# Two parts of 64 tokens per core instead of one of 128: the first part's experts beside the second half's keys, values and delta rule

## The chip, the cores and the metric

The kernel runs as one launch on all 8 NeuronCores of one Trainium2 chip. The cores don't talk to each other; each works from the same inputs in HBM and writes its own tokens' rows of the output. On a core five engines run side by side: TensorE (PE; PEld are its weight loads), VectorE (DVE), ScalarE (ACT), GpSimd (POOL) and SyncE (SP), which only issues DMAs. They meet through semaphores. Time is the device time of the slowest core in microseconds. Before: median 1082.09 us of 3 runs (1080.6 to 1083.62).

## What is computed

One decoder block over 1024 tokens behind 16 meta tokens, width 1024, all float32. The reference, cut to what matters here:

```python
h = layer_norm(concat(meta, x))
proj = h @ w_in        # pool inputs, q, k, v, z, beta and decay logits, two gates
y_a  = causal_multiscale_pool(xp) @ w_br_pool
q, k, v = silu(causal_depthwise_conv(qkv))          # 4 taps
q, k = l2norm(q), l2norm(k)                         # 8 heads of 128
o = gated_delta_rule_chunked(q, k, v, beta, g)      # chunks of 64, state 128x128 a head:
    # v_new = u_c - w_c @ state; out = q_dec @ state + attn @ v_new
    # state = state * decay + k_dec.T @ v_new       (u_c, w_c: a triangular solve)
y_b = (rms_norm(o) * silu(z)) @ w_br_delta
h = layer_norm(ALPHA * h + (sigmoid(g1) * y_a + sigmoid(g2) * y_b) @ w_out)
# experts: for each of 8 heads two score rows over 128 keys, top 16 of each,
# the best 16 of their sums: 16 of 16384 experts a head, 128 a token
s1, s2 = q1 @ sub_k1.T, q2 @ sub_k2.T
idx, gate = top16(top16(s1) + top16(s2)), softmax(score)
hid = u_tab[idx] . h ;  act = gelu(hid) * gate
h = layer_norm(ALPHA * h + sum(act * v_tab[idx]))
```

The delta rule is a recurrence over the tokens: the output of a chunk needs the state behind all chunks before it, and the state needs keys and values, not queries. The experts, on the other hand, need only a token's own row. A row of u_tab and the row of v_tab of the same expert lie side by side (peer_uv), 8 KB; a core fetches 128 tokens x 128 experts of them, 134 MB.

## The kernel before, in words

The layout of the 8 cores: each core owns 128 tokens of the sequence. It is given the prefix that ends with them, with zeros ahead of it, as 1040 rows (16 meta tokens and 1024 on the last core), 17 chunks of 64, of which the last two are its own. So each core computes keys, values and states for the whole of it, and queries, gates, mix and experts for its own 128 tokens only. No core waits for another.

The program is a row of phases, each with its own on-chip tensors, its own semaphores and, at its end, a barrier of all engines (`Phase`, L83). Within a phase each engine has a block of code written by hand, and the order in it is the order on the engine. The phases, with their times in the profile:

- `embed_norm_phase` (0 to 61.9 us): layer norm of 9 tiles of rows (bias and gain on GpSimd, L300), transposed to columns and split in a high and a low part (hT_hi, hT_lo).
- `keys_values_phase` (61.9 to 251): 16 blocks of 128 channels (8 heads of keys, 8 of values). Each is 96 matmuls of 260 columns (L436), three products hi x hi, lo x hi and hi x lo for float32 precision; ScalarE takes the result out (L452), VectorE convolves with 4 taps over 1040 columns (L509, L511), ScalarE applies SiLU (L459). The next weight block (w_kv, 0.5 MB) is split by a cast on ScalarE (L446) and a subtraction on VectorE (L502). Everything has two buffers.
- `own_phase` (251 to 408): 20 blocks of w_own (pool inputs, q and z) against the window of 144 owned columns (L759), and between them gram products of the keys, decays, and the triangular solve of all chunks: it goes by HBM, where A is stored and read back in skewed 16x16 blocks, solved in rounds on VectorE (L923, L924), and stored again (L692). Then the gates (L785, weights in blocks of 1 MB).
- `delta_phase` (408 to 565): `delta_order` (L949) writes the order of stages of a pair of chunks; the pairs overlap by stage. GpSimd makes the decays and masks (L1035), TensorE transposes (L1086), solves and updates (L1100, L1139), VectorE adds to the state (L1240). While this runs, the delta branch's weights (4 MB of w_branches) are fetched.
- `mix_phase` (565 to 623.5): both branches' products (L1311, L1322), the gated sum, w_out (L1332, 4 MB fetched here), layer norm; the first four w_query blocks are fetched too.
- `experts_phase` (623.5 to 1083.3): 16 query blocks (w_query, 0.5 MB each in 4 buffers, L1467), scores (L1460), the search `best` on VectorE (L1519 to L1555) for a head at a time; then 128 gathers, one for each of 8 x 16 slots, each of 128 rows (one for each token) of 8 KB, issued by GpSimd (L1449) into a ring of 12 rows of tensors. For each slot VectorE forms the dot product (L1562), ScalarE GELU (L1502) for 4 slots together, VectorE the activation (L1571), ScalarE a diagonal matrix of it (L1509), and TensorE adds diagonal x v rows to peer_acc in two products of 512 columns (L1476). A row of the ring is free when its product is done.

## Time and profile before

| | |
|---|---|
| median of 3 runs | 1082.09 us (1080.6 to 1083.62) |
| the profiled execution, slowest core (5) | 1084.99 us, of which the span 1083.3 |
| spans of the 8 cores | 1067.0 to 1083.3 us |
| granted clock, mean | 0.885 to 0.894 |
| busy: PE / DVE / ACT / POOL | 75% / 52% / 21% / 29% |
| DMA | 200.68 MB, mean 185 GB/s; expert rows 134.23 MB of it |

How to read it: busy time is what an engine spends in its own instructions; idle time before an instruction is put down to the instruction, on another engine or a DMA queue, that released it. A line such as "L1476 PE MATMUL out<-in ... x176 | 94.9, 701 | 47.0 <-ACT" says: line 1476 of the kernel, 176 records, 94.9 us busy in all, 701 ns one, 47.0 us idle before them, ended by ScalarE. A float32 matmul is in the trace as two records. In the windows, PEclk is the mean granted TensorE clock (1.00 is 2.4 GHz), the DMA share the mean busy share of the core's 16 DMA engines.

### The profile page before, as it was taken

What the parts mean: (1) busy time and instruction counts of PE and PEld (TensorE: products, weight loads), DVE (VectorE), ACT (ScalarE), POOL (GpSimd) and SP (SyncE); (2) the same over time, 40 slices, a digit from 0 to 9 for tenths busy, and PEclk for the clock granted to TensorE, in tenths of its full rate; (3) what the DMA queues carried; (4) which work ended last, traced back from release to release, by engine and by line L of the source; (5) the groups of instructions that cost most, each with busy time, mean ns of one, the idle gap of its engine ahead of it and who ended that gap; (6) DMA issues with size and microseconds to landing.
All of it is one profiled execution on the core that took longest, in us unless ns stands there. A gap on an engine that the chain in (4) does not pass through costs nothing. (4 is left out here: it accounts for less than half of the span.)

```text
span 1083.3 us, 14215 instructions; the slowest of 8 cores (1067.0 to 1083.3 us)
## 1 busy us (share of the span) xinstructions
PE 807.5 (75%) x5576; PEld 594.8 (55%) x5576; DVE 560.3 (52%) x1162; ACT 231.7 (21%) x499; POOL 310.5 (29%) x292
## 2 busy tenths in 40 slices
PE   1599999997774594899988685576667766666764
PEld 0489999996674584888863385332223322222222
DVE  5835455455474162666652263637465655644444
ACT  2532222222210031233330011312121212121111
POOL 3700000003120004788940031133333333333220
PEclk9999999999896696999999887788888888889897
DMA  6111111114844361111168069999999999999990
GB/s 179 59 42 40 41 57 40 46 53 100 186 138 147 93 208 43 36 39 38 36 242 291 0 224 334 322 300 332 339 338 345 331 341 336 341 339 339 340 332 20
DMA packets 58040, 200.68 MB, mean 185 GB/s; under 512 B 22502, under 2 KB 31334, under 8 KB 40054
## 3 DMA queue, kind: packets, MB, share of 16 engines
q0 software_dynamic: 18432, 134.23, 36.5%
q1 hardware_dynamic: 39542, 65.55, 20.4%
q8 instruction: 45, 0.74, 0.3%
q14 instruction: 21, 0.17, 0.0%
HBM read 194.21 MB, written 5.55 MB: 184 GB/s over the span
## 5 line engine op out<-in xcount | busy, mean ns | idle before, releaser
L1476 PE MATMUL peer_acc<-kT,peer_diag 128*128 128x512 f32 x176 | 94.9, 701 | 47.0 <-ACT peer_diag L1509 47.0
L1476 PE MATMUL peer_acc<-vT,peer_diag 128*128 128x512 f32 x168 | 89.8, 695 | 39.1 <-ACT peer_diag L1509 39.1
L1476 PE MATMUL peer_acc<-peer_rows,peer_diag 128*128 128x512 f32 x160 | 83.9, 685 | 36.5 <-ACT peer_diag L1509 36.5
L1509 ACT ACTIVATE peer_diag<-const_ident,peer_act 128x128 f32<-128x128 f32 x126 | 40.6, 390 | 318.3 <-DVE peer_act L1571 311.6
L1476 PEld LDWEIGHTS peer_acc<-kT,peer_diag 128*128 128x128 f32 x176 | 38.9, 227 | 102.5 <-ACT peer_diag L1509 55.6
L1562 DVE SCALAR_TENSOR_TENSOR vT<-vT,h_own 128x1024 f32<-128x1024 f32 x44 | 53.4, 1224 | 73.2 <-DMA vT<-in_peer_uv,peer_idx 73.1
L1476 PEld LDWEIGHTS peer_acc<-vT,peer_diag 128*128 128x128 f32 x168 | 36.6, 224 | 92.1 <-ACT peer_diag L1509 47.4
L1449 POOL DMA_INDIRECT kT<-in_peer_uv,peer_idx x44 | 46.6, 1060 | 129.2 <-PE peer_acc L1476 112.0
L1562 DVE SCALAR_TENSOR_TENSOR kT<-kT,h_own 128x1024 f32<-128x1024 f32 x44 | 53.3, 1224 | 57.3 <-DMA kT<-in_peer_uv,peer_idx 57.2
L1476 PEld LDWEIGHTS peer_acc<-peer_rows,peer_diag 128*128 128x128 f32 x160 | 34.5, 222 | 85.7 <-ACT peer_diag L1509 44.0
L436 PE MATMUL kv_m<-hT_hi,kv_wl 128*128 128x260 f32 x480 | 77.4, 284 | 0.0
L436 PE MATMUL kv_m<-hT_lo,kv_wh 128*128 128x260 f32 x480 | 77.0, 283 | 0.0
L436 PE MATMUL kv_m<-hT_hi,kv_wh 128*128 128x260 f32 x480 | 77.0, 282 | 0.0
L1562 DVE SCALAR_TENSOR_TENSOR peer_rows<-peer_rows,h_own 128x1024 f32<-128x1024 f32 x40 | 48.6, 1225 | 54.8 <-DMA peer_rows<-in_peer_uv,peer_idx 54.7
L1449 POOL DMA_INDIRECT vT<-in_peer_uv,peer_idx x44 | 46.9, 1066 | 83.8 <-PE peer_acc L1476 80.9
L436 PEld LDWEIGHTS kv_m<-hT_hi,kv_wl 128*128 128x128 f32 x480 | 66.0, 188 | 0.0
L436 PEld LDWEIGHTS kv_m<-hT_hi,kv_wh 128*128 128x128 f32 x480 | 65.8, 189 | 0.1
L511 DVE SCALAR_TENSOR_TENSOR kv_c<-kv_y,kv_taps,kv_c 128x1040 f32<-128x1040 f32 (+1 forms) x57 | 64.5, 1131 | 2.0
L436 PEld LDWEIGHTS kv_m<-hT_lo,kv_wh 128*128 128x128 f32 x480 | 65.4, 188 | 0.0
L1449 POOL DMA_INDIRECT peer_rows<-in_peer_uv,peer_idx x40 | 42.6, 1064 | 71.2 <-PE peer_acc L1476 69.6
L698 POOL MEMSET own_eps<- 128x1 f32 x1 | 0.1, 98 | 193.3 <-POOLq L97 193.3
L759 PE MATMUL own_m<-hT_win,w_own 128*128 128x144 f32 x160 | 31.3, 367 | 27.4 <-DMA w_own<-in_w_own 21.8
(322 smaller groups left out, 1465.2 us busy)
## 6 DMA issues: line engine op xcount, KB each, us to landing
w_kv<-in_w_kv SPq DMA_DIRECT2D x16, 512.0 KB, 3.9
own_wg<-in_w_gates SPq DMA_DIRECT2D x8, 1024.0 KB, 5.5
w_query<-in_w_query SPq DMA_DIRECT2D x16, 512.0 KB, 7.6
w_own<-in_w_own SPq DMA_DIRECT2D x10, 512.0 KB, 6.7
own_w<-in_w_own SPq DMA_DIRECT2D x10, 512.0 KB, 6.7
ln_x<-in_x SPq DMA_DIRECT2D x8, 512.0 KB, 4.3
vT<-in_w_branches SPq DMA_DIRECT2D x1, 4096.0 KB, 20.4
mix_w_out<-in_w_out SPq DMA_DIRECT2D x1, 4096.0 KB, 14.1
```

The lines of the kernel that those rows point to most:

```text
L436: last = nc.tensor.matmul(M[u][:, c, 0:PIECE], w[:, b, :], k[h][:, b, c * PIECE:(c + 1) * PIECE], start=b == 0 and w is WH[u] and h == "hT ...
L511: ins = nc.vector.scalar_tensor_tensor(out=c, in0=y[:, j:j + size], scalar=taps[:, n, j:j + 1], in1=c, op0=ALU.mult, op1=ALU.add)
L698: pool.memset(eps[:], L2_EPS).then_inc(sig["setup"], 1)
L759: last = nc.tensor.matmul(M[n % 2][:, 0:WIN], W[n % BUFS][:, b, :], k["hT_win"][:, b, :], start=b == 0, stop=b == DB - 1)
L1449: nc.gpsimd.indirect_dma_start(ROWS[s % RING], None, io["peer_uv"], bass.IndirectOffsetOnAxis(ap=IDX[:, s:s + 1], axis=0)).then_inc(rows_i ...
L1476: last = nc.tensor.matmul(ACC[:, c, :], DIAG[n % DIAGS][:], ROWS[s % RING][:, D + c * 512:D + (c + 1) * 512], start=n == 0, stop=n == len( ...
L1509: nc.scalar.activation(DIAG[n % DIAGS][:], k["ident"][:], ACT.Copy, scale=ACTV[:, s:s + 1]).then_inc(sig["diag"], 1)
L1562: stt(out=u, in0=u, scalar=1.0, in1=k["h1"][:], op0=ALU.mult, op1=ALU.mult, accum_out=HID[:, s:s + 1]).then_inc(sig["dot"], 1)
```

## The change

Each core still owns 128 tokens, now as two parts of 64: core c's are tokens 64c to 64c + 63 of the first half of the sequence and the same of the second. The phases become: first norm (16 + 512 rows), keys and values of the first half (9 chunks; the second half's rows are normed inside it), owned projections of both parts, delta rule of the first half, mix and queries of part 0, keys and values of the second half (8 chunks), its delta rule, mix and queries of part 1, and the last phase.

Since a part has 64 tokens, two heads stand on the 128 partitions: tokens of an even head on partitions 0 to 63, of the odd one on 64 to 127 (`rows(e)`). A gather now fetches 64 tokens x 2 heads; there are 64 for each part, 128 in all. Products whose stationary tile has 64 columns are issued in pairs, one for each half of the output partitions.

The experts are a class (`Experts`) whose `vector_turn`, `scalar_turn`, `tensor_turn` and `pool_turn` do two slots each. The second half's keys and values phase calls one turn behind each of its 16 blocks, its delta rule 16 more at the stages join32 and weights, the last phase the remaining 32 (part 1). The search is cut in thirds, one in each of the first nine turns. The ring has 5 rows in the keys and values phase and in the delta rule (laid by hand in free places), 13 in the last phase. The casts' low part in the keys and values phases moves from VectorE to GpSimd, one convolution tap to ScalarE, and the solving rounds stand at the end of each half's keys and values phase. Weights for the mix and queries and w_kv are fetched once for each half. The pool branch's product moves to the owned projections.

The diff, cut to its core:

```diff
+ROUNDS = 2
 OWN = SEQ // CORES
+PART = OWN // ROUNDS
 T = N_META + SEQ
-TILES = 1 + SEQ // P
+TA = N_META + SEQ // 2
+TB = SEQ // 2
 HEADS = 8
 HD = 128
 PAIRS = HEADS // 2
 CHUNK = 64
 PAD = CHUNK - N_META
...
+    GRAM_AT = {9: [0, 1], 10: [2, 3], 11: [4]}
+    STORE_AT = {13: [0, 1], 14: [2, 3], 15: [4]}
+    at_block = lambda table, n: [j for j in table.get(n, []) if j < NG]
+    FACTORS_AT = 13
+    ROUNDS_AT = {14: range(1, 8), 15: range(8, BLK)}
+    NORM_AT = {1: 0, 2: 1, 5: 2, 6: 3}
...
+    turns = {}
+    if pr:
+        per_chunk = (pr.PER_PART - NKV) // NCH
+        spots = [i for i, (stage, c) in enumerate(order) if stage in ("join32", "weights")]
+        for j in range(per_chunk * NCH):
+            turns.setdefault(spots[j * len(spots) // (per_chunk * NCH)], []).append(NKV + j)
...
+    BATCH = 2
...
+    def gather(self, pool, upto):
+
+        nc = self.nc
+        while self.issued < min(upto, self.limit):
+            g = self.issued
+            s, r = g % self.PAIR_SLOTS, self.slot[g]
+            if s % self.K == 0:
+                pool.wait_ge(self.sig["idx"], g // self.K + 1)
+            if self.before[g] >= 0:
+                pool.wait_ge(self.sig["used"], self.before[g] + 1)
+            nc.gpsimd.indirect_dma_start(self.rows[r][:], None, self.io["peer_uv"],
+                                         bass.IndirectOffsetOnAxis(ap=self.IDX[:, s:s + 1], axis=0)).then_inc(self.rows_in[r], 16)
+            self.issued += 1
+
+    def pool_turn(self, pool, i):
+        self.gather(pool, self.BATCH * (i + 1) + self.ahead)
...
+    def vector_turn(self, dve, i):
+        nc = self.nc
+        part, local = i // self.PER_PART, i % self.PER_PART
+        for g in range(i * self.BATCH, (i + 1) * self.BATCH):
+            r, s = self.slot[g], g % self.PAIR_SLOTS
+            u = self.rows[r][:, 0:D]
+            dve.wait_ge(self.rows_in[r], 16 * self.nth[g])
+            nc.vector.scalar_tensor_tensor(out=u, in0=u, scalar=1.0, in1=self.k["h1d"][part][:], op0=ALU.mult, op1=ALU.mult,
+                                           accum_out=self.HID[:, s:s + 1]).then_inc(self.sig["dot"], 1)
+        if local < 3 * (PAIRS - 1):
+            self.best(dve, part * PAIRS + 1 + local // 3, local % 3)
+        s = i * self.BATCH % self.PAIR_SLOTS
+        m, at = s // self.K, s % self.K
+        if at == 0:
+            dve.wait_ge(self.sig["exp"], part * PAIRS + m + 1)
+            self.step(dve, nc.vector.reciprocal(self.total[:, m:m + 1], self.total[:, m:m + 1]))
+        dve.wait_ge(self.sig["gelu"], i + 1)
+        mine = slice(s, s + self.BATCH)
+        nc.vector.scalar_tensor_tensor(out=self.ACTV[:, mine], in0=self.GEL[:, mine], scalar=self.total[:, m:m + 1], in1=self.SO[:, m, at:at + self.BATCH],
+                                       op0=ALU.mult, op1=ALU.mult).then_inc(self.sig["act"], 1)
...
+        s = i * self.BATCH % self.PAIR_SLOTS
+        mine = slice(s, s + self.BATCH)
+        act.wait_ge(self.sig["dot"], (i + 1) * self.BATCH)
+        nc.scalar.activation(self.GEL[:, mine], self.HID[:, mine], ACT.Gelu).then_inc(self.sig["gelu"], 1)
+        act.wait_ge(self.sig["act"], i + 1)
+        for g in range(i * self.BATCH, (i + 1) * self.BATCH):
+            if g >= self.DIAGS:
+                act.wait_ge(self.sig["used"], g - self.DIAGS + 1)
+            s = g % self.PAIR_SLOTS
+            nc.scalar.activation(self.DIAG[g % self.DIAGS][:], self.k["token"][:], ACT.Copy, scale=self.ACTV[:, s:s + 1]).then_inc(self.sig["diag"], 1)
...
+        for g in range(i * self.BATCH, (i + 1) * self.BATCH):
+            r, s = self.slot[g], g % self.PAIR_SLOTS
+            pe.wait_ge(self.sig["diag"], g + 1)
+            for e in range(2):
+                last = nc.tensor.matmul(self.ACC[rows(e), :], self.DIAG[g % self.DIAGS][:], self.rows[r][:, D + e * HALF:D + (e + 1) * HALF],
+                                        start=s == 0, stop=s == self.PAIR_SLOTS - 1)
+            last.then_inc(self.sig["used"], 1)
+        self.done_turn = i
+
...
-            for c in range(NH):
-                for h in range(HEADS):
-                    last = mm(YB[:, c, :], oT[:, h, :], WD[:, h, c * 512:(c + 1) * 512], start=h == 0, stop=h == HEADS - 1)
+            pe.wait_ge(sig["oT"], 1)
+            pe.wait_ge(k["w_delta_in"], 16 * HEADS * (part + 1))
+            for h in range(HEADS):
+                for e in range(2):
+                    last = mm(YB[rows(e), :], oT[:, h, :], WD[h][:, e * HALF:(e + 1) * HALF], start=h == 0, stop=h == HEADS - 1)
...
-    RING = 12
...
+        pr = Experts(nc, k, io, fix, pr_scratch)
+        pr.ACC = ctx.enter_context(nc.psum_tensor("acc0", [P, 512], F32))
+        pr.SC = nc.alloc_sbuf_tensor_at("scores_a", [P, PAIRS, 2, N_KEYS], F32, offset=late_at)
+        top = pr.add_rows([row(f"ring{r}", top_at - (r + 1) * 8 * KB, 2 * D) for r in range(4)])
+        lasting = top[0:2] + pr.add_rows([row("ring_parts", late_at + 4 * KB, 2 * D)])
+        shared = pr.add_rows([row(f"ring_h{r}", hT2_at + r * 8 * KB, 2 * D) for r in range(2)])
+
+        used_in_kv = pr.BATCH * (NKV - 1)
+        pr.place(lasting[2:] + top, used_in_kv)
+        pr.place(lasting, len(lasting))
+        pr.limit = len(pr.slot)
+        pr.place(lasting + shared, pr.PAIR_SLOTS - len(pr.slot))
+        pr.ahead = 3
...
+        k["w_kv"] = [nc.alloc_sbuf_tensor_at(f"w_kv_b{u}", [P, DB, P], F32, offset=rest_at + u * 4 * KB) for u in range(2)]
+        mix_phase(nc, k, io, 0, Region(nc, rest_at + 12 * KB, top_at - AHEAD * 4 * KB - rest_at - 12 * KB), pr, pr.ahead)
+
+
+        kv_phase(nc, k, io, 1, Region(nc, rest_at + 8 * KB, top_at - 32 * KB - rest_at - 8 * KB), None, None, pr)
+        pr.limit = len(pr.slot)
+        k["wo_ahead"] = list(range(4))
+        k["w_out"] = [row(f"w_out_b{n}", hT2_at + (16 + 4 * n) * KB) for n in range(4)] + [row(f"w_out_b{n}", rest_at + (n - 4) * 4 * KB) for n in range(4, DB)]
+        k["w_delta"] = [row(f"w_delta_b{h}", kv_at + h // 4 * A_CHUNKS * KV + h % 4 * 4 * KB) for h in range(HEADS)]
+        delta_phase(nc, k, io, 1, Region(nc, rest_at, top_at - 16 * KB - rest_at), pr)
+
+        pr.ahead = 5
+        more = [row(f"ring_kv{r}", kv_at + r * 8 * KB, 2 * D) for r in range(4)] + [row(f"ring_g{r}", hT2_at + (16 + r * 8) * KB, 2 * D) for r in range(2)]
+        more += [row(f"ring_r{r}", top_at - (3 + r) * 8 * KB, 2 * D) for r in range(2)]
+        pr.place(lasting + shared, pr.ahead)
+        pr.place(lasting + shared + pr.add_rows(more), pr.PAIR_SLOTS - pr.ahead)
+        pr.limit = len(pr.slot)
+        pr.SC = nc.alloc_sbuf_tensor_at("scores_b", [P, PAIRS, 2, N_KEYS], F32, offset=late_at + 20 * KB)
+        mix_phase(nc, k, io, 1, Region(nc, rest_at + 16 * KB, top_at - 16 * KB - rest_at - 16 * KB), pr, pr.ahead)
+        pr.ahead = len(lasting + shared) + len(more) - 2
+        experts_phase(nc, k, io, Region(nc, rest_at, 32 * KB), pr)
 
...
-    a["w_query"] = blocks(peer_wq[0])
+    a["w_query"] = blocks(peer_wq[0], 4 * P)
```

TensorE in the keys and values, before: L436 is the product of one block, kv_wh and kv_wl the weights' high and low part.

```order
L436 MATMUL kv_m<-hT_hi,kv_wh 128x260 x4
L436 MATMUL kv_m<-hT_lo,kv_wh 128x260 x4
L436 MATMUL kv_m<-hT_hi,kv_wl 128x260 x4
L436 MATMUL kv_m<-hT_hi,kv_wh 128x260 x4
L436 MATMUL kv_m<-hT_lo,kv_wh 128x260 x4
L436 MATMUL kv_m<-hT_hi,kv_wl 128x260 x4
```

TensorE after, at the same place of the second half: L639 is the product, L1655 the expert rows' product (ring_parts and ring_4385 are rows of the ring).

```order
L639 MATMUL kvb_m<-hT_hi,kvb_wh_4779 128x512
L639 MATMUL kvb_m<-hT_lo,kvb_wh_4779 128x512
L639 MATMUL kvb_m<-hT_hi,kvb_wl_4781 128x512
L1655 MATMUL acc<-ring_parts,px_diag_4366 64x512 x2
L1655 MATMUL acc<-ring_4385,px_diag_4367 64x512 x2
L639 MATMUL kvb_m<-hT_hi,kvb_wh_4778 128x512
L639 MATMUL kvb_m<-hT_lo,kvb_wh_4778 128x512
L639 MATMUL kvb_m<-hT_hi,kvb_wl_4780 128x512
```

The four pieces of 260 columns have become one of 512, and four expert products of 512 columns with a 64-column diagonal stand behind each block.

ScalarE in the keys and values, before: take, SiLU in two pieces, cast.

```order
L452 COPY kv_y<-kv_m 128x1040
L458 ACT_TABLE_LOAD
L458 ACTIVATE kT<-kv_c 128x16
L459 ACTIVATE kT<-kv_c 128x16x64
L446 CAST kv_wh<-w_kv 128x1024
L452 COPY kv_y<-kv_m 128x1040
```

ScalarE after, in the second half: halo, take, first tap, cast, SiLU (L692), then the expert turn: GELU (L1635) and two diagonals (L1641).

```order
L682 COPY kvb_y_4782<-carry 128x3
L669 COPY kvb_y_4782<-kvb_m 128x512
L672 ACTIVATE kvb_c_4784<-kvb_m,kvb_taps 128x512
L662 CAST kvb_wh_4778<-w_kv_b_4392 128x1024
L692 ACT_TABLE_LOAD
L692 ACTIVATE kT<-kvb_c_4784 128x8x64
L1635 ACT_TABLE_LOAD
L1635 ACTIVATE px_gelu<-px_hid 128x2
L1641 ACTIVATE px_diag_4366<-const_token,px_act 128x64
L1641 ACTIVATE px_diag_4367<-const_token,px_act 128x64
L682 COPY kvb_y_4783<-carry 128x3
```

Behind the block's own work stand a GELU and two diagonals, and a table load ahead of SiLU and of GELU in each block.

GpSimd in the delta rule, before: L1035 makes decays, scaled keys and masks.

```order
L1035 TENSOR_TENSOR delta_state_decayed<-delta_state,chunk_decay 128x1024 x2
L1035 TENSOR_TENSOR delta_z_decay<-delta_zt,be 128x512 x2
L1035 TENSOR_TENSOR delta_k_scaled<-delta_k_rows,ks 128x512 x2
L1035 TENSOR_TENSOR delta_m<-delta_a,const_between 128x512 x4
L1035 TENSOR_TENSOR delta_state_decayed<-delta_state,chunk_decay 128x1024 x2
```

GpSimd after, in the second half: L1253 is the same work, L1544 are gathers of expert rows.

```order
L1253 TENSOR_TENSOR db_state_decayed<-state,chunk_decay 128x1024
L1544 DMA ring_h_4390<-in_peer_uv,px_idx 128x2048
L1544 DMA ring_h_4391<-in_peer_uv,px_idx 128x2048
L1544 DMA ring_parts<-in_peer_uv,px_idx 128x2048
L1544 DMA ring_4385<-in_peer_uv,px_idx 128x2048
L1253 TENSOR_TENSOR db_state_decayed<-state,chunk_decay 128x1024
L1253 TENSOR_TENSOR db_z_decay_6630<-db_zt_6614,be 128x512
L1253 TENSOR_TENSOR db_z_decay_6631<-db_zt_6615,be 128x512
L1253 TENSOR_TENSOR db_k_scaled_6638<-db_k_rows_6636,ks 128x512
L1544 DMA ring_4386<-in_peer_uv,px_idx 128x2048
L1544 DMA ring_h_4390<-in_peer_uv,px_idx 128x2048
```

Between the decays and masks of the chunks stand two or four gathers, each with its wait for a free row of the ring.

## Rows read from the trace of the kernel before

**Rows 1.** Busy us by stretch, core 5: start:end, length, PE, PEld, DVE, ACT, POOL, clock, DMA.

```profile
0.00:61.90 61.90, 24.27 (x144) 19.26 (x144) 42.15 (x73) 24.00 (x34) 31.88 (x39) 1.00 0.35 104
61.90:251.00 189.10, 189.03 (x1626) 188.35 (x1627) 96.16 (x107) 54.22 (x73) 0.90 (x5) 1.00 0.15 46
251.00:408.00 157.00, 109.21 (x789) 95.52 (x787) 74.30 (x157) 29.74 (x75) 22.91 (x28) 0.83 0.59 151
408.00:565.00 157.00, 131.23 (x2124) 121.08 (x2124) 93.22 (x162) 43.87 (x88) 118.32 (x91) 0.93 0.21 71
565.00:623.50 58.50, 43.49 (x104) 20.15 (x104) 14.05 (x19) 4.87 (x7) 0.00 (x0) 0.86 0.42 144
623.50:686.00 62.50, 42.02 (x288) 40.38 (x288) 28.14 (x104) 11.49 (x39) 12.44 (x13) 0.77 0.87 286
686.00:1058.00 372.00, 254.84 (x480) 104.45 (x480) 201.76 (x527) 59.85 (x174) 124.05 (x116) 0.85 0.98 333
1058.00:1083.30 25.30, 13.43 (x24) 5.56 (x24) 10.50 (x16) 3.66 (x9) 0.00 (x0) 0.71 0.05 21
```

**Rows 2.** Chain of waits: start us, length us, what.

```profile
660.97 17.05 DMA w_query<-in_w_query
992.53 15.03 DMA kT<-in_peer_uv,peer_idx
```

**Rows 3.** Groups by line, keys and values: columns as in the page's part 5.

```profile
L436 PE MATMUL kv_m<-hT_hi,kv_wl 128*128 128x260 f32 x480 | 77.4, 284 | 0.0
L511 DVE SCALAR_TENSOR_TENSOR kv_c<-kv_y,kv_taps,kv_c 128x1040 f32<-128x1040 f32 (+1 forms) x57 | 64.5, 1131 | 2.0
L446 ACT CAST kv_wh<-w_kv 128x1024 fp32r<-128x1024 f32 x16 | 16.5, 1033 | 1.2 <-PEq L97 1.2
```

**Rows 4.** Timeline, end of the owned projections: start us, us, engine, line, operation.

```profile
393.90 1.33 DVE L924 TENSOR_REDUCE own_z_blocks<-own_row_products 128x75 f32<-128x1125 f32 x1
396.36 11.83 SPq L692 DMA_DIRECT2D z_skewed<-own_z_blocks  x20
```

**Rows 5.** Timeline of TensorE: a projection block and the delta branch's product.

```profile
303.86 2.23 PE L759 MATMUL own_m<-hT_win,w_own 128*128 128x144 f32 x16
...
577.09 14.00 PE L1322 MATMUL mix_yb<-vT,mix_oT 128*128 128x512 f32 x32 [1.38 <-DVE mix_oT L1354]
```

**Rows 6.** Groups by line, delta rule: a 64-column and a 128-column tile.

```profile
L1100 PE MATMUL delta_v_new_sum<-delta_state,delta_wT 128*64 128x128 f32 x272 | 18.5, 275 | 6.4 <-DVE delta_state L1240 6.4
L1139 PE MATMUL delta_bx<-delta_z_decay,delta_k_rows 128*128 128x128 f32 x136 | 18.8, 284 | 0.0
```

**Rows 7.** Timeline of TensorE: first transposes of two neighbouring chunk pairs.

```profile
506.61 0.60 PE L1086 MATMUL delta_bx<-const_ident,kT 128*128 128x128 f32 x4
...
521.99 0.60 PE L1086 MATMUL delta_bx<-const_ident,kT 128*128 128x128 f32 x4
```

**Rows 8.** Groups by line, experts: one dot product, one gather's issue.

```profile
L1562 DVE SCALAR_TENSOR_TENSOR kT<-kT,h_own 128x1024 f32<-128x1024 f32 x44 | 53.3, 1224 | 57.3 <-DMA kT<-in_peer_uv,peer_idx 57.2
L1449 POOL DMA_INDIRECT kT<-in_peer_uv,peer_idx x44 | 46.6, 1060 | 129.2 <-PE peer_acc L1476 112.0 <-DVE peer_idx L1555 16.2 <-issue 1.1
```

**Rows 9.** Timeline of VectorE: begin and end of one head pair's search.

```profile
639.91 0.29 DVE L1519 MAX8 peer_v<-peer_scores 128x8 f32<-128x128 f32 x1
...
649.33 0.17 DVE L1555 SCALAR_TENSOR_TENSOR peer_idx<-peer_sel 128x16 uint32<-128x16 f32 x1
```

**Rows 10.** Timeline of ScalarE: a table load between a copy and an exponential.

```profile
681.86 0.27 ACT L1494 COPY peer_scores<-peer_sp 128x128 f32<-128x128 f32 x1 [0.46 <-PE peer_sp L1460]
682.14 1.28 ACT L1483 ACT_TABLE_LOAD   x1
683.44 0.31 ACT L1483 ACTIVATE peer_score<-peer_score,peer_top 128x16 f32<-128x16 f32 x1
```

**Rows 11.** The page's DMA issues: KB each, median us from issue to landing.

```profile
w_kv<-in_w_kv SPq DMA_DIRECT2D x16, 512.0 KB, 3.9
w_query<-in_w_query SPq DMA_DIRECT2D x16, 512.0 KB, 7.6
```

1934 lines of the change are left out of this document (1111 added, 823 removed).

## The prediction, made before the changed kernel was run

> **What bounds the kernel now.** I read the busy times in eight stretches first (one per stage), because a mean over the span mixes stages with different limits [rows 1]. The reader is to see two kinds of stage. In the keys and values (61.9 to 251 us) TensorE is busy 189.03 of 189.10 us while the DMA share is 0.15. In the experts (686 to 1058 us) the DMA share is 0.98 at 333 GB/s while TensorE has 254.84 of 372 us and GpSimd, VectorE and ScalarE less. The delta rule (408 to 565 us) uses 0.21 of the DMA and, with TensorE at 131.23 of 157 us and VectorE at 93.22, is a chain between engines. So the expert fetch, which is a pure DMA stage, stands behind stages that leave DMA idle. Second the chain of waits, which says the same of the experts: its long pieces are arrivals of expert rows, as 15.03 us from 992.53 on, and, ahead of them, 17.05 us for a piece of w_query [rows 2]. Then the groups by line for durations.
>
> An expert gather moves 128 rows of 8 KB, 1.05 MB; at 333 GB/s [rows 1] that is 3.15 us, and I use 3.11 (339 GB/s, as most slices of the page have). 128 gathers are 398 us: the floor of the last stage now.
>
> **The change part by part**, as the times of the new stages. The sum is made against the profiled execution: span 1083.3 us, 1.7 us around it, 1084.99 in all, 2.9 us above the median of 1082.09.
>
> *First norm, 50 us.* Six tiles of the prefix instead of nine. VectorE is busy 42.15 us for nine [rows 1], 4.7 a tile, so 61.9 − 3 × 4.6 = 48, and 2 for the rows fetched by part.
>
> *Keys and values of the first half, 139.* 16 blocks of 528 columns instead of 1040: 189.1/16 = 11.8 us a block becomes 5.9, 94 in all. On top come what stood elsewhere or had cover: the start 4, logits, decays, gram products and transposes about 15 of TensorE, stalls 3 (the convolution's VectorE work per block halves too, 4 × 1.13/2 = 2.3 us [rows 3], the cast of ScalarE, 1.03 [rows 3], and a take half that long stay below 5.9). The solving rounds and the stores of the skewed blocks, 1.33 for the reduction and 11.83 us of SyncE's issue for 20 stores [rows 4], are no longer beside the owned projections but at the stage's end: 12 + 7 for half the stores; 4.5 for the barrier. That is 94 + 4 + 15 + 3 + 12 + 7 + 4.5 = 139.
>
> *Owned projections, 106.* 20 blocks of 16 matmuls; one takes 2.23 us of TensorE [rows 5]; windows of 160 columns instead of 144 give 2.5, and 0.1 for some at a lower clock: 52. Start 9, gates 28 (unchanged), the pool branch 7 (moved here from the mix), copying the parts apart by DMA 5 and the barrier 5. Before, the stage took 157 because gram, decays and rounds were in it.
>
> *Delta rule, first half, 92.* Two chunks take 15.34 to 15.38 us, read from one pair's first transpose to the next, as 506.61 and 521.99 [rows 7]. 9 chunks: 19.3 before the first steady pair, 3 × 15.34, and 26 for the last chunk and the output: 92. A single VV bank would cost a little; I take none, since TensorE's part of a pair is not the whole pitch.
>
> *Mixes, 73 and 76.* One mix of 128 tokens takes 58.5 us, and queries and scores until the fetch is steady 62.5: 121 [rows 1]. Now each is done twice for 64 tokens. Bytes don't halve: per part 4 MB w_delta, 4 MB w_out and 8 MB w_query, 17 MB, at 286 GB/s [rows 1] 58 us. Matmuls do: stationary tiles of 64 columns go in pairs to the two column halves of the array. The row for that is the delta rule's product with 64-column tiles: 18.5/136 = 0.136 us for a product in its two halves, against 18.8/68 = 0.276 for a full-width one (each product has two records) [rows 6]. So YB falls from 14.00 us, 0.875 for each of its 16 products [rows 5], to about 7.5. I put 66 us of work and loads, 4 of barrier and 3 for a lower clock after idle (0.77 granted at 623 to 686 [rows 1]): 73; the second waits also for its first gathers, 76. Together 28 us more than the 121 of before. TensorE at full width would make each column-halved product twice as dear; that bound is rival two.
>
> *Keys and values of the second half with 16 expert turns, 200.* By TensorE alone this would be 94 + 10. But the turn puts a serial chain through ScalarE and VectorE into every block: take and first tap 1.2 us, three taps 1.7, two dots of 1.22 [rows 8], a third of the top-16 search b, the activations 0.2, two diagonals 0.6, and about 1 for the semaphores between: 7.1 + b. A search takes 9.6 us, from its first maximum at 639.91 to its index at 649.33 [rows 9]; in thirds 1.7, 1.7, 6.2. Nine blocks: 9 × 7.1 + 3 × 9.6 = 93. Then two blocks with gram work at 15, five at about 8: 70. Start 11, tail with the rounds and stores 19, barrier 4, clock 3: 93 + 70 + 11 + 19 + 4 + 3 = 200. The 33 gathers need 33 × 3.11 = 103 us of DMA beside it and are covered.
>
> In that chain ScalarE alternates SiLU and GELU, so each block has two table loads, some three. The rows: a load takes 1.28 us; it starts at 682.14, 0.01 us behind the copy's end, and the exponential at 683.44, 0.02 us behind the load's [rows 10]. ScalarE's sum in a block is then 0.5 + 0.2 + 0.5 + 1.0 + 0.5 + 0.25 + 0.6 + 2 × 1.28 = 6.1 us, inside the 7.1, and the loads stand while VectorE works: no term. The Trainium skill's "ScalarE: Activation LUTs", What ACT_TABLE_LOAD costs, puts a switch at about 2.66 us, of which 1.38 us is a drain. By that page ScalarE would need 8.9 us a block and set the pitch: 16 × 1.8 = 29 us more here. The rows show no such gap on either side of the load, so my sum goes by them.
>
> *Delta rule of the second half with 16 turns, 133.* A pair of chunks is 15.34; VectorE is already busy 93.22/157 = 0.59 of it, 9.1 us. Four turns add 4 × (2 × 1.22 + 0.22) = 10.7. If all were hidden a pair would be 19.8 (VectorE's sum), if all were serial 15.3 + 4 × 3.9 = 31; I take 28, near the serial end, since the turns stand at the joins and not in gaps. 10 + 3 × 28 + 23 + 14 for starts and ends = 131, and 2. The 31 gathers need 96 us. They are issued from GpSimd, in whose row there is a wait until a ring row is free: the decays behind it wait too. Price of one gather's issue 1.06 us [rows 8], 31 × 1.06 = 33 of GpSimd, which is busy 118.32 of 157 [rows 1], for 8 of 17 chunks 56: sum 89, below 133.
>
> *Last stage, 199.* 5 gathers of the second part are made in the mix, 59 remain: 59 × 3.11 = 183.5. Start 2, and behind the last arrival 14 (25.3 after 1058 less the arrivals in it, halved products): 199. Before, the experts took 460 from the mix's end (623.5) to the span's.
>
> Sum: 50 + 139 + 106 + 92 + 73 + 200 + 133 + 76 + 199 = 1068. Stage against stage: norm 62 to 50, −12; keys, values and owned projections 346 to 139 + 106 + 200, +99; delta rule 157 to 225, +68; mixes and queries 121 to 149, +28; the fetch 397 to 199, −198. That is −15 on 1083. With 1.7 around the span and 2.9 off for the profiled execution: **1067 us**, 1.4% faster.
>
> **The rivals.** One: *turns overlap.* The chains are not serial; the second kv stage then goes by the sum of ScalarE, about 6.1 a block, and the delta rule by the DMA (96 + start and end 18 = 114): 200 − 25 and 133 − 15 = 40 less, **1030**. For it: before, VectorE and ScalarE run ahead with two buffers; against: each turn's GELU waits for its dots and VectorE waits for the GELU.
>
> Two: *column halves don't overlap in these shapes.* Every 512-column product of a 64-column tile then costs 0.875 us, and a pair twice what I put: YB, MX and queries of both parts +58 (7.5 + 7.5 + 14 each), and the slots in the two stages that carry turns +20, so **1145**. Against: the row of 0.136 [rows 6]. The Trainium skill's "TensorEngine Tiling (Array Packing)", Theoretical Speedup, allows up to twice for tiles of up to 64, and its Key Properties say that changing the mode drains the engine. The delta rule has both kinds in turn, and the 6.4 us idle before its 64-column tiles are put down to VectorE [rows 6], so I add nothing.
>
> Three, the one on the slower side: *small and weight transfers queue behind gathers.* In the stages where a gather stands, the DMA share is 0.87 to 0.98 and a piece of w_query landed 7.6 us after its issue against 3.9 for a like piece of w_kv [rows 11]; one was waited for 17.05 us [rows 2]. The second kv stage loads 16 such blocks, then gathers and stores thousands of small skewed rows; the delta rule loads chunks; the mixes load 17 MB. If each of these waits behind 2 or 3 gathers (6 to 9 us) where the buffers hold one block: 5 loads × 4 in kv, 8 in the delta rule, 10 in mix 1: about 38, **1105**. It decides from about 16 us on, where the gain is gone. For it: the ring puts up to five gathers, 15 us of DMA, ahead of a load; against: w_kv blocks are issued two blocks (15 us) early.
>
> Four: *no overlap*, a ring of five rows empties each time and gathers and turns follow each other: about 120 + 103 in the second kv stage and 80 + 96 in its delta rule, 399 instead of 333, **1133**.
>
> **How the numbers follow.** Forecast 0.42 (its own range 1048 to 1084: the delta pair at 20 or 31 is −24 or +9, the kv cycle ±1 us a block is ±16, mixes ±10), rival one 0.20, two 0.07, three 0.28, four 0.03. Under 1025 lies 0.07 and over 1115 0.13. A measurement of this kernel can tell about 0.3% from no change, 3 us. Faster: 0.36 of the forecast, and 0.20: 0.56. Same: 0.04 of the forecast, 0.04 of rival three: 0.08. Slower: 0.02 + 0.24 + 0.07 + 0.03 = 0.36.
>
> **What would show it.** In the profile after: kv blocks of the first half at 5.9 us; blocks of the second half at 9, 9, 13 us and then 8, with TensorE about two thirds busy; a delta pair at 28; the last stage at DMA share 0.98 and 185 us; mixes at 70 to 80; YB products 7.5 us. Wrong if kv blocks in the second half stand at 6 to 7 (rival one), if halved products take 14 us (two), or if TensorE or ScalarE wait there for w_kv, chunks or instructions by over 16 us together (three).

## The result: 10% slower, and the profile after

The changed kernel takes 1191.93 us (median of 4 runs, 1190.34 to 1192.8) against 1082.86 for the kernel before (4 runs): a ratio of 1.1013 with a 95% interval of 1.0987 to 1.1039. Forecast were 1067 us and a range of 1025 to 1115; both the sign and the range were missed. The profiled core is again core 5, with a span of 1191.1 us against 1083.3; the eight cores lie between 1174.1 and 1191.1 us. In some executions the cores of one die show a lower granted clock and take a few per cent longer; here both dies stand at 0.81, and the times given below are of executions without it.

The busy shares on the page after; before they were 75%, 52%, 21% and 29% for PE, DVE, ACT and POOL:

```profile
PE 753.2 (63%) x5334; PEld 509.2 (43%) x5334; DVE 626.6 (53%) x1274; ACT 351.7 (30%) x708; POOL 418.0 (35%) x342
```

No engine is near full over the span, so the stages decide. Busy times of core 5 in the new stages, columns as in [rows 1]: stretch, its length, busy time (and count) of PE, PEld, DVE, ACT and POOL, granted clock, DMA share, GB/s:

```profile
50.30:226.90 176.60, 121.17 (x1020) 114.29 (x1020) 112.82 (x159) 84.74 (x144) 69.18 (x45) 0.87 0.27 74
226.90:321.60 94.70, 86.52 (x505) 76.42 (x505) 17.70 (x53) 19.95 (x55) 1.30 (x4) 0.97 0.73 231
321.60:421.30 99.70, 75.18 (x1130) 66.99 (x1130) 49.77 (x86) 23.95 (x48) 64.89 (x52) 0.90 0.30 95
421.30:486.00 64.70, 43.01 (x246) 20.54 (x247) 17.09 (x61) 9.63 (x22) 3.42 (x4) 0.83 0.72 249
486.00:715.80 229.80, 154.25 (x726) 94.63 (x727) 157.73 (x337) 117.00 (x195) 92.65 (x61) 0.83 0.56 181
715.80:913.70 197.90, 118.14 (x1130) 83.05 (x1130) 108.13 (x158) 32.65 (x91) 91.08 (x75) 0.77 0.57 205
913.70:974.10 60.40, 40.99 (x246) 19.74 (x246) 16.89 (x60) 9.63 (x21) 0.00 (x0) 0.87 0.61 217
974.10:1191.10 217.00, 99.20 (x260) 22.20 (x260) 118.84 (x312) 38.45 (x113) 69.43 (x64) 0.67 0.91 314
```

The reader is to see that TensorE, which had 189.03 of 189.10 us in the keys and values of before [rows 1], has 121.17 of 176.60 and 154.25 of 229.80 in the two halves: a stage that was bound by one full engine has become two in which no engine is full. The same work in two pieces, by forecast and measured:

| stage | forecast | after | before |
|---|---|---|---|
| first norm | 50 | 50.3 | 61.9 |
| keys and values, first half | 139 | 176.6 | |
| owned projections | 106 | 94.7 | |
| keys and values, second half, 16 turns | 200 | 229.8 | 346.1 for the three |
| delta rule, first half | 92 | 99.7 | |
| delta rule, second half, 16 turns | 133 | 197.9 | 157 for the two |
| mixes | 73 + 76 | 64.7 + 60.4 | 121, with queries |
| last stage (fetch) | 199 | 217.0 | 397.3 |

The fetch gives back 180 us and the norm 12; keys, values and projections take 155 more, the delta rule 141 more. Two terms carry the miss of 123 us: the second delta rule (+65) and the first keys and values (+38); then come the second keys and values (+30) and the last stage (+18), against −28 in the projections, mixes and first delta rule together (−11, −24, +8).

The chain of waits of the kernel after (start, us, what) shows the last stage to be what it was before, a row of arrivals, as in [rows 2]:

```profile
976.74 9.07 DMA out_bias<-in_ln_b
...
1031.70 29.55 DMA ring_r<-in_peer_uv,px_idx
...
1102.73 33.46 DMA ring_g<-in_peer_uv,px_idx
...
1175.89 1.25 DVE ring_r L1613 x2
```

The last row arrives at 1175.9; 15 us of work stand behind it.

### The profile page after: what moved, and what is told of

It reads as the page before. It is cut to its first block and busy times, and to the rows that moved or that the text cites. A ratio compares the mean times of both kernels' runs of the same rounds, so it can differ in the third digit from the quotient of the medians.

```text
span 1191.1 us, 14194 instructions; the slowest of 8 cores (1174.1 to 1191.1 us)
## 1 busy us (share of the span) xinstructions
PE 753.2 (63%) x5334; PEld 509.2 (43%) x5334; DVE 626.6 (53%) x1274; ACT 351.7 (30%) x708; POOL 418.0 (35%) x342
## 5 line engine op out<-in xcount | busy, mean ns | idle before, releaser
L803 DVE SCALAR_TENSOR_TENSOR kvb_c<-kvb_y,kvb_taps,kvb_c 128x512 f32<-128x512 f32 (+1 forms) x51 | 62.9, 1234 | 58.7 <-ACT kvb_c L672 57.5
L1635 ACT ACTIVATE px_gelu<-px_hid 128x2 f32<-128x2 f32 x64 | 13.0, 204 | 254.9 <-DVE ring L1613 78.8
L526 POOL TENSOR_TENSOR kvb_wl<-w_kv_b,kvb_wh 128x1024 fp32r<-128x1024 f32 x16 | 43.8, 2740 | 103.6 <-ACT kvb_wh L662 103.6
L1613 DVE SCALAR_TENSOR_TENSOR ring<-ring,h1d 128x1024 f32<-128x1024 f32 x48 | 67.5, 1424 | 22.7 <-DMA ring<-in_peer_uv,px_idx 22.6
L803 DVE SCALAR_TENSOR_TENSOR kva_c<-kva_y,kva_taps,kva_c 128x528 f32<-128x528 f32 (+1 forms) x51 | 65.1, 1279 | 25.5 <-ACT kva_c L672 24.2
L1655 PE MATMUL acc<-ring,px_diag 128*64 128x512 f32 x152 | 48.2, 747 | 44.9 <-ACT px_diag L1641 44.9
L1544 POOL DMA_INDIRECT ring<-in_peer_uv,px_idx x48 | 54.5, 1136 | 61.9 <-PE acc L1655 31.2
L1544 POOL DMA_INDIRECT ring_h<-in_peer_uv,px_idx x23 | 24.3, 1055 | 130.4 <-POOLq L115 80.6
L1641 ACT ACTIVATE px_diag<-const_token,px_act 128x64 f32<-128x64 f32 x128 | 37.6, 341 | 65.3 <-DVE px_act L1624 65.3
L639 PE MATMUL kva_m<-hT_hi,kva_wh 128*128 128x264 f32 x240 | 52.4, 301 | 0.0
L639 PE MATMUL kva_m<-hT_lo,kva_wh 128*128 128x264 f32 x240 | 50.3, 292 | 0.0
L639 PE MATMUL kvb_m<-hT_hi,kvb_wh 128*128 128x512 f32 x120 | 50.3, 419 | 0.0
L639 PE MATMUL kva_m<-hT_hi,kva_wl 128*128 128x264 f32 x240 | 50.2, 291 | 0.0
L639 PE MATMUL kvb_m<-hT_lo,kvb_wh 128*128 128x512 f32 x120 | 48.0, 400 | 0.0
L639 PE MATMUL kvb_m<-hT_hi,kvb_wl 128*128 128x512 f32 x120 | 47.3, 394 | 0.0
L1544 POOL DMA_INDIRECT ring_parts<-in_peer_uv,px_idx x18 | 20.1, 1119 | 60.7 <-DVE px_idx L1598 48.9
L639 PEld LDWEIGHTS kva_m<-hT_hi,kva_wh 128*128 128x128 f32 x240 | 39.2, 196 | 1.9 <-issue 1.4
L1655 PEld LDWEIGHTS acc<-ring,px_diag 128*64 128x64 f32 x152 | 11.0, 160 | 66.2 <-ACT px_diag L1641 52.5
```

The costliest lines, as they stand in the source:

```text
L526: nc.gpsimd.tensor_tensor(WL[n % 2][:], W[n % 2][:], WH[n % 2][:].bitcast(F32), ALU.subtract).then_inc(sig["wl"], 1)
L639: last = nc.tensor.matmul(M[u][:, c, 0:piece], w[:, b, :], h[:, b, c * piece:(c + 1) * piece], start=b == 0 and w is WH[u] and h is hi, st ...
L803: ins = stt(out=c, in0=y[:, j:j + width], scalar=taps[:, n, j:j + 1], in1=c, op0=ALU.mult, op1=ALU.add)
L1544: nc.gpsimd.indirect_dma_start(self.rows[r][:], None, self.io["peer_uv"], bass.IndirectOffsetOnAxis(ap=self.IDX[:, s:s + 1], axis=0)).then ...
L1613: nc.vector.scalar_tensor_tensor(out=u, in0=u, scalar=1.0, in1=self.k["h1d"][part][:], op0=ALU.mult, op1=ALU.mult, accum_out=self.HID[:, s ...
L1635: nc.scalar.activation(self.GEL[:, mine], self.HID[:, mine], ACT.Gelu).then_inc(self.sig["gelu"], 1)
```

## The experiments

What had to be told apart: what the halving costs by itself, what the turns cost by themselves, and, within the turns, rows that arrive late, the place where turns stand, the handshake between engines, and work that got slower because another engine runs beside it. Ratios are to the kernel before, run on the same chip; the kernel before took 1081.7 to 1089.7 us on these chips, so absolute times of two experiments can differ by 0.7% for the chip alone. Stage times are core 5's, in the order first keys and values, second keys and values, second delta rule (176.6, 229.8, 197.9 in the changed kernel). Core 5 has the longest second delta rule of the eight cores of the changed kernel; their medians are 176.3, 227.6 and 190.1 us (181.2 to 197.9 in the last). A gain in that stage read from core 5 is thus some 8 us too high, and the median over the cores stands beside it where it matters.

**The changed kernel without its first part's experts.** All 64 gathers of part 0, their searches and turns are left out, and so that part's expert term of the output.

```diff
-        kv_phase(nc, k, io, 1, Region(...), None, None, pr)
+        kv_phase(nc, k, io, 1, Region(...), None, None)
-        delta_phase(nc, k, io, 1, Region(nc, rest_at, top_at - 16 * KB - rest_at), pr)
+        delta_phase(nc, k, io, 1, Region(nc, rest_at, top_at - 16 * KB - rest_at))
```

> The changed kernel without the experts of part 0: their searches, gathers, turns and products are left out, so half of the output lacks its experts; everything else stands. It gives the bare length of the two stages that carried turns. Turn theory (the turns are a serial chain and set both stages): keys and values of the second half 228 to about 150 us, its delta rule 201 to about 92 us, the whole about 1000 us. Rival (the stages are long because of the clock, the barrier and the weights, and turns are mostly beside them): 228 to about 190 and 201 to about 160, the whole about 1110.

Measured: 1014.62 us, ratio 0.9355 (0.9247 to 0.9462), span of core 5 995.8. Its windows, columns as above, for the first and second keys and values, the second delta rule and the last stage:

```profile
48.10:223.00 174.90, 120.00 (x1020) 113.64 (x1020) 112.59 (x159) 84.67 (x144) 69.72 (x45) 0.87 0.27 75
...
479.60:624.10 144.50, 109.71 (x606) 85.59 (x607) 88.24 (x129) 68.48 (x114) 56.16 (x31) 0.92 0.26 70
624.10:713.30 89.20, 67.17 (x994) 60.05 (x994) 43.63 (x76) 21.38 (x42) 55.26 (x44) 0.90 0.27 91
...
776.40:995.80 219.40, 100.77 (x260) 22.21 (x260) 118.88 (x312) 38.44 (x113) 72.63 (x64) 0.65 0.91 311
```

This is the account of the whole case. By core 5 the 16 turns cost 229.8 − 144.5 = 85 us in the keys and values and 197.9 − 89.2 = 109 in the delta rule, 194 together; what they hide, by the prediction's price, is 64 gathers × 3.11 = 199. The overlap is worth about 4 us. By the medians of the eight cores (1182.5 us in the changed kernel, 1000.4 here) the turns cost 182 and the overlap is worth 17; these runs don't tell it closer, but it is small either way. And the two halves by themselves cost: 995.8 + 199 = 1195 for a kernel of two halves with no overlap, against 1083.3, or +111, and +123 by the medians (1000.4 + 199 against 1076.3). The +111 are norm −14, keys, values and projections +66, delta rule +35, mixes +4, and +21 for the fetch, whose last 64 gathers take 219.4 us with start and end.

**The low part of w_kv on VectorE again**, where the kernel before has it.

```diff
 def lo_part(n):
-    pool.wait_ge(sig["wh"], n + 1)
-    nc.gpsimd.tensor_tensor(WL[n % 2][:], W[n % 2][:], WH[n % 2][:].bitcast(F32), ALU.subtract)...
+    dve.wait_ge(sig["wh"], n + 1)
+    tt(WL[n % 2][:], W[n % 2][:], WH[n % 2][:].bitcast(F32), ALU.subtract)...
```

> The changed kernel with one edit: the low part of each weight block is made on VectorE again, not on GpSimd, in both keys and values stages. Port theory: VectorE's two-input instructions stand still while a two-input instruction of GpSimd runs, so the three taps of a block took 4.3 us and not 1.7; without GpSimd's 2.8 us beside them they take about 1.8, and VectorE gets 1.23 us for the low part. The first stage falls from 173 to about 150 us, the second from 228 to about 205, the whole by about 45 us to 1145. Rival, the taps are slow by themselves in their new shape (512 and 528 columns, the first tap from ScalarE): they stay at 4.3 us, VectorE has 1.23 us more a block, both stages get 0 to 20 us longer, the whole 1190 to 1230.

Measured: 1173.9 us, 1.0815 (1.074 to 1.089); stages 164.0, 222.1, 189.9. Groups by form (count, busy us, mean ns, idle before and its releaser), first of the changed kernel:

```profile
L803 DVE SCALAR_TENSOR_TENSOR kva_c<-kva_y,kva_taps,kva_c 128x528 f32<-128x528 f32 x45 | 62.3, 1384 | 25.3 <-ACT kva_c L672 24.2
L803 DVE SCALAR_TENSOR_TENSOR kvb_c<-kvb_y,kvb_taps,kvb_c 128x512 f32<-128x512 f32 x45 | 60.0, 1334 | 58.6 <-ACT kvb_c L672 57.5
L526 POOL TENSOR_TENSOR kvb_wl<-w_kv_b,kvb_wh 128x1024 fp32r<-128x1024 f32 x16 | 43.8, 2740 | 103.6 <-ACT kvb_wh L662 103.6
```

and of this experiment:

```profile
L795 DVE SCALAR_TENSOR_TENSOR kvb_c<-kvb_y,kvb_taps,kvb_c 128x512 f32<-128x512 f32 x45 | 33.8, 752 | 32.8 <-ACT kvb_c L664 31.7
L855 DVE TENSOR_TENSOR kvb_wl<-w_kv_b,kvb_wh 128x1024 fp32r<-128x1024 f32 x16 | 21.6, 1351 | 35.0 <-ACT kvb_wh L654 35.0
```

A tap of 512 columns takes 752 ns instead of 1334 once GpSimd no longer works beside it. The rows of the changed kernel show where the mean comes from. VectorE and GpSimd around 128 us (start, us, engine, line, what, idle before):

```profile
128.34 4.38 DVE L803 SCALAR_TENSOR_TENSOR kva_c<-kva_y,kva_taps,kva_c 128x528 f32<-128x528 f32 x3 [2.25 <-ACT kva_c L672]
129.35 2.81 POOL L526 TENSOR_TENSOR kva_wl<-w_kv_a,kva_wh 128x1024 fp32r<-128x1024 f32 x1 [6.48 <-ACT kva_wh L662]
```

Three taps take 4.38 us where one meets GpSimd's 2.81, and 2.38 where none does (at 100.31). The loss is a wait: one tap stands until GpSimd is through. In the second half 32 of the 45 taps take 0.75 us and 13 take 2.73 to 2.94, with nothing between. In both halves it is about 0.6 us for each of 45 taps, 26 us; the stages gained 13 and 8, less than expected: VectorE now does the 1.35 us itself, and one wait for w_kv of 15.0 us appeared in the second stage.

**The taps accumulate in PSUM**, so that no tap reads two operands from SBUF; GpSimd keeps the low part.

```diff
-nc.scalar.mul(pieces(C[u][:]), banks(u), taps[:, n, TAPS - 1:TAPS])
+nc.scalar.mul(banks(u), banks(u), taps[:, n, TAPS - 1:TAPS])
 ...
-stt(out=c, in0=y[:, j:j + width], scalar=taps[:, n, j:j + 1], in1=c, ...)
+stt(out=by(c) if j == TAPS - 2 else acc, in0=by(y[:, j:j + width]), scalar=taps[:, n, j:j + 1], in1=acc, ...)
```

> The changed kernel with one edit: the convolution adds up in PSUM and not in SBUF, so that each tap on VectorE reads one input from SBUF and one from PSUM; GpSimd still makes the low part beside it. Port theory in its narrow form (the two engines exclude each other only where VectorE's instruction has two inputs in SBUF): the taps fall from 1.33 to about 0.65 us each although GpSimd's instruction runs at the same time, the first stage from 177 to about 155 us, the second from 230 to about 205, the whole by 35 to 45 us. Wide form (VectorE stands still beside GpSimd whatever it reads): the taps stay at 1.3 us and the whole within 8 us of 1192. Rival without a port (the taps are slow by their shape): the same as the wide form, and e1's fall to 0.75 to 0.9 us speaks against it already.

Measured: 1172.01 us, 1.0744 (1.0691 to 1.0798); stages 163.7, 216.9, 191.6, span 1156.5. VectorE and GpSimd at 566 us of this experiment:

```profile
566.16 1.55 DVE L812 SCALAR_TENSOR_TENSOR kvb_m<-kvb_y,kvb_taps,kvb_m 128x512 f32<-128x512 f32 x2 [2.04 <-ACT kvb_m L673]
567.10 2.40 POOL L526 TENSOR_TENSOR kvb_wl<-w_kv_b,kvb_wh 128x1024 fp32r<-128x1024 f32 x1 [2.76 <-ACT kvb_wh L662]
567.75 0.75 DVE L812 SCALAR_TENSOR_TENSOR kvb_c<-kvb_y,kvb_taps,kvb_m 128x512 f32<-128x512 f32 x1
```

Here the last tap starts 0.65 us into GpSimd's instruction and takes 0.75 us all the same; GpSimd's fell from 2740 to 2390 ns on the mean. This is a wait for something that both engines share on their way to SBUF, and it goes away with the second SBUF operand. It is the rule of the Trainium skill's "SBUF — State Buffer", SBUF: two separate sides: VectorE and GpSimd share a port pair as an exclusive lock that is held for the whole instruction, and only instructions of certain kinds on VectorE, those that read two operands from SBUF among them, need it. The rows above agree (0.75 against 2.73 to 2.94 us for one tap). It speaks against this change, and the prediction did not weigh it.

**The same edit in the kernel before**: low part on GpSimd, all else untouched.

```diff
-            lo_part(0)
-            lo_part(1)
...
+            for n in range(N):
+                pool.wait_ge(sig["wh"], n + 1)
+                nc.gpsimd.tensor_tensor(WL[n % 2][:], W[n % 2][:], WH[n % 2][:].bitcast(F32), ALU.subtract)...
```

> The kernel of before with one part of the change alone: the low part of the weight blocks is made on GpSimd and no longer on VectorE. Port theory: the taps that meet GpSimd's 2.4 us are blocked for it, so the mean of the 1040-column taps rises from 1.13 to about 1.5 us or more, but a block of 11.8 us of TensorE has room for it (VectorE is busy 96 of 189 us there): the stage stays within 3 us of 189 and the whole within 0.5 percent of before. If the move costs by itself (the later low part makes TensorE wait), the stage gets over 5 us longer.

Measured: 1090.17 us, 1.0017 (0.9994 to 1.004), the keys and values 195.0 us instead of 194.2 (both counted to the first instruction behind the stage's barrier, at 256.1 us in the kernel before, and not to 251 as in [rows 1]). The groups of this experiment:

```profile
L511 DVE SCALAR_TENSOR_TENSOR kv_c<-kv_y,kv_taps,kv_c 128x1040 f32<-128x1040 f32 x45 | 58.6, 1302 | 1.6
L403 POOL TENSOR_TENSOR kv_wl<-w_kv,kv_wh 128x1024 fp32r<-128x1024 f32 x16 | 38.2, 2388 | 138.8 <-ACT kv_wh L450 138.8
```

In the kernel before the taps of 1040 columns read the same, 45 of them with a mean of 1302 ns, so the expected 1.5 us a tap did not come. In the kernel before, ScalarE casts w_kv behind the SiLU, so GpSimd is through (109.05 to 111.4 us) before the taps start (113.59). In the changed kernel the cast stands ahead of the SiLU, and GpSimd's instruction falls into the taps. So the loss hangs on what meets in time, not on the move to GpSimd alone; that the order on ScalarE sets it is read from the two traces, and no run changed that order alone.

**The turns of the delta rule apart**: one at every second stage of the chains instead of two together at the joins.

```diff
-        spots = [i for i, (stage, c) in enumerate(order) if stage in ("join32", "weights")]
+        spots = [i for i, (stage, c) in enumerate(order) if stage in ("mul32", "mul64", "join64", "take") and (c - c0) % 2]
```

> The changed kernel with another place for the turns in the second half's delta rule: one each behind mul32, mul64, join64 and take of a pair's second chunk, where they were two by two behind join32 and weights of both chunks. Order theory (the engines' queues stand still behind two turns in a row): a pair falls from 45 to about 36 us, the stage from 201 to about 170, the whole by about 30 us. Ring theory (the stage is as long as it takes five rows of the ring to come back for the next gathers): four rows are in use at a time less, but 8 gathers a pair still need each row's full round, so a pair stays within 3 us of 45 and the whole within 10 us of 1192.

Measured: 1169.01 us, 1.0818 (1.0724 to 1.0913); stages 176.6, 226.2, 165.4. 32 us come back in the stage that the edit touches, 23 by the medians of the cores (190.1 to 167.2).

**Seven ring rows instead of five** beside the second half, in memory that w_out's first blocks held.

```diff
+        free = pr.add_rows([row(f"ring_g{r}", hT2_at + (16 + r * 8) * KB, 2 * D) for r in range(2)])
-        pr.place(lasting + shared, pr.PAIR_SLOTS - len(pr.slot))
+        pr.place(lasting + shared + free, pr.PAIR_SLOTS - len(pr.slot))
-        k["wo_ahead"] = list(range(4))
+        k["wo_ahead"] = []
```

> The changed kernel with a ring of 7 rows and not 5 in the second half's delta rule, 5 gathers ahead of the turn and not 3; the two rows lie where four blocks of w_out were fetched ahead, which are now fetched in the mix. Ring theory: with two more rows under way the waits for expert rows (37 us of VectorE in that stage) go, a pair falls from 45 to about 36 us, the stage from 201 to about 165, and the mix of part 1 gets 5 to 10 us longer: the whole about 1165. Order theory: the rows are there in time, but the turns stand in the engines' queues as before: the stage within 8 us of 201, the whole 1190 to 1200.

Measured: 1168.41 us, 1.0778 (1.0693 to 1.0863); stages 176.1, 227.0, 163.8. 34 us back in the delta rule, 26 by the medians (190.1 to 163.9), and 3 in the keys and values.

**Rows that are already there.** In the first part only the first use of each ring row is fetched; later slots use the old rows, so they compute with the wrong experts, at the same work.

```diff
+            self.real.append(not (g < self.PAIR_SLOTS and last[r] >= 0))
 ...
+            if not self.real[g]:
+                self.issued += 1
+                continue
```

> The changed kernel, where the gathers of part 0 are left out but for the first one into each of its 7 ring rows; all of its dots, GELUs, diagonals and products are still made, on rows that lie there (so the first half of the output is not the reference's). No turn waits for DMA or for a free row. Ring theory (in the second half's delta rule the round of a ring row through gather, dot and product is what the turns wait for): that stage falls from 198 to about 135 us. Order theory (the turns wait for each other in the engines' queues): it stays above 175. For the keys and values stage both expect little, since VectorE waited 4 us for rows there: 230 to about 225; if it falls under 215, the gathers cost it something else (loads behind them, GpSimd's issue beside VectorE).

Measured: 1151.13 and 1152.13 us, 1.0569 (1.0518 to 1.0619); stages 177.2, 220.0, 151.0. So rows that come late cost 47 us in the delta rule and 10 in the keys and values, 37 and 7 by the medians. In the changed kernel it looks thus. One expert round trip in the delta rule, by start, us, engine:

```profile
783.90 0.94 POOL L1544 DMA_INDIRECT ring_parts<-in_peer_uv,px_idx  x1 [1.39 <-PE acc L1655]
...
787.89 1.23 DVE L1613 SCALAR_TENSOR_TENSOR ring_h<-ring_h,h1d 128x1024 f32<-128x1024 f32 x1 [4.31 <-DMA ring_h<-in_peer_uv,px_idx]
...
789.16 0.20 ACT L1635 ACTIVATE px_gelu<-px_hid 128x2 f32<-128x2 f32 x1 [6.43 <-DVE ring_h L1613]
789.39 0.22 DVE L1624 SCALAR_TENSOR_TENSOR px_act<-px_gelu,px_total,px_score 128x2 f32<-128x2 f32 x1 [0.27 <-ACT px_gelu L1635]
789.65 0.59 ACT L1641 ACTIVATE px_diag<-const_token,px_act 128x64 f32<-128x64 f32 x2 [0.29 <-DVE px_act L1624]
...
796.58 1.08 PE L1655 MATMUL acc<-ring,px_diag 128*64 128x512 f32 x4
797.95 1.66 POOL L1544 DMA_INDIRECT ring<-in_peer_uv,px_idx  x1 [0.27 <-PE acc L1655]
```

The diagonals are ready at 790.24, TensorE comes to the product at 796.58, behind chunk work, and the row that this frees is asked for at 797.95. With five rows in the ring the next dot waits for a row whose gather could not start. And while VectorE or GpSimd waits for its turn, the chunk's work behind it waits too: idle time of TensorE and GpSimd from 712 to 913 us (total, count, longest), of which the first two stand before a product of the chunk and a gather,

```profile
PE db_bx L1309 <- ACT db_wT L1411: 33.0, 3, 11.1
...
POOL ring_h L1544 <- PE acc L1655: 28.7, 5, 12.1
POOL ring L1544 <- PE acc L1655: 23.2, 6, 12.2
```

**Both: rows there, and turns apart.**

```diff
+            if not self.real[g]:
+                self.issued += 1
+                continue
-        ... if stage in ("join32", "weights")]
+        ... if stage in ("mul32", "mul64", "join64", "take") and (c - c0) % 2]
```

> e3 and e6 together: the turns of the second half's delta rule apart, and on rows that lie there (one gather into each ring row, the others left out). Two causes theory (the round of a ring row and the place of the turns each cost their own): the stage, 198 us in the changed kernel, 165 with turns apart and 151 with rows that lie there, falls to about 120. One cause theory (apart helps only since it gives the rows time): it stays within 5 us of 151.

Measured: 1136.59 us, 1.0427 (1.037 to 1.0484); stages 176.2, 221.5, 137.6. Placing is worth 13 us where rows are there and 32 where they are late (15 and 23 by the medians): late rows and turns at the joins partly are one cost.

**And without the handshake**: the GELU, the activations and the diagonals of a turn are made one and two turns later, TensorE's products three later, so that no engine has to wait for another within a turn. The rows are there and the turns apart, as in the experiment before.

```diff
 def vector_turn(self, dve, i):
+    if local >= 2:
+        self.activate(dve, i - 2)
     self.dots(dve, i)
 def tensor_turn(self, pe, i):
+    if i % self.PER_PART >= 3:
+        self.use(pe, i - 3)
```

> e10 with the turn drawn apart in time: turn i makes its dots, the GELU of turn i-1, the activations and diagonals of turn i-2 and the products of turn i-3, so that no engine waits inside a turn for what another does in the same turn. Handshake theory (a turn costs what its round VectorE, ScalarE, VectorE, ScalarE, TensorE takes, because the engines stand in their queues for it): the second half's delta rule falls by 15 us or more against e10, towards the bare 89 plus VectorE's own 43, and its keys and values stage from 220 to under 195. Rival (it is the engines' own sums of work): both within 6 us of e10.

Measured: 1113.45 us in a single run, 2.2% above the kernel before (1089.7 us on this chip), and with no interval; stages 179.0, 196.2, 137.2. The two second stages of the kernel with the handshake, columns as above:

```profile
485.35:706.83 221.48, 150.61 (x726) 92.71 (x726) 159.29 (x337) 116.77 (x195) 59.94 (x33) 0.85 0.19 55
706.83:844.41 137.58, 104.45 (x1130) 69.47 (x1130) 99.45 (x158) 32.05 (x90) 72.83 (x46) 0.85 0.21 70
```

and without:

```profile
487.56:683.75 196.19, 145.57 (x710) 93.81 (x710) 152.94 (x335) 111.76 (x188) 54.89 (x33) 0.86 0.23 62
683.75:820.99 137.24, 106.00 (x1146) 71.32 (x1146) 100.64 (x160) 33.65 (x96) 74.50 (x46) 0.86 0.23 77
```

The chain VectorE to ScalarE to VectorE to ScalarE costs 25 us in the keys and values, 1.6 a turn (the two last products of that stage, 16 records of TensorE, move into the next one), and nothing in the delta rule, where 15 us or more were expected. The eight cores agree: 219.8 to 222.5 us with the handshake in the keys and values, 196.1 to 197.6 without. What remains, 196.2 − 144.5 = 52 and 137.2 − 89.2 = 48 us, goes with the turns' own work on the engines, which was not tested further: VectorE's busy time grows by 65 and 57 us over the kernel without turns.

**The search behind the dots of its turn** instead of ahead.

```diff
-        if local < 3 * (PAIRS - 1):
-            self.best(dve, part * PAIRS + 1 + local // 3, local % 3)
         s = i * self.BATCH
 ...
+        if local < 3 * (PAIRS - 1):
+            self.best(dve, part * PAIRS + 1 + local // 3, local % 3)
```

> The changed kernel with one edit: in a turn, VectorE makes the activations as soon as the GELU is there and runs its third of the search behind them, no longer between the dots and the activations. Serial chain theory (a block of the second half is 7.1 us plus the search's third, plus 2.5 for the blocked taps): the third goes out of the chain, while VectorE's own sum of a block stays, so nine blocks save about 1.5 us each with a short third and 3 to 4 with the long one, about 20 us of the 230 of this stage; the whole about 1172. Rival (VectorE's sum of work sets the block, so its order is of no matter): the stage within 5 us of 230, the whole within 8 us of 1192. The delta rule, which has no search, stays within 3 us of 198 in both.

Measured: 1190.87 us, 1.0926 (1.0884 to 1.0968); stages 178.4, 223.7, 191.2. 6 us come back in the second keys and values (3 by the medians) instead of 20: the search isn't waited for through the chain, it stands in VectorE's sum of 157.73 us [the windows above], wherever it is put. The 191.2 is no gain, since the median of the cores is 191.1 here and 190.1 in the changed kernel.

**Four edits at once** (low part on VectorE, turns apart, seven rows, search last) **and, second, the same with SiLU in place of GELU**, which changes the values but not the work, so that ScalarE needs no table load between them.

```diff
-nc.scalar.activation(self.GEL[:, mine], self.HID[:, mine], ACT.Gelu)
+nc.scalar.activation(self.GEL[:, mine], self.HID[:, mine], ACT.Silu)
```

> Four edits together on the changed kernel: the low part on VectorE (e1), turns apart (e3), ring of 7 rows (e4), search behind the activations (e5). If what they take away are different waits they add up: 1192 less 18, 23, 23 and 20 is about 1108, with the second half's delta rule at about 140 us and its keys and values at about 200. If turns apart and a longer ring cure the same wait, the delta rule stays at 155 to 165 and the whole at about 1130. Neither expects it below the kernel of before (1082).

> The four edits of e8, and SiLU in the place of GELU in the turns, so that ScalarE needs no other table between a block's SiLU and its turn (the values of the experts are other ones). In e8 ScalarE is busy without a gap in plain blocks of the second half: 8.7 us with three table loads of 1.28. Table theory: 1 to 2 loads a block go, blocks of 8.7 to 10.3 us fall by 1.3 to 2.5 each, the stage from 212 to 180 to 190 us, the whole by 20 to 30 us. If a switch cost 2.66 us, twice as much would go. Rival (VectorE and TensorE are right behind ScalarE): the stage falls by less than 8 us.

Measured: 1146.98 us, 1.0538 (1.0494 to 1.0583), and 1146.5 us, 1.0537 (1.0463 to 1.061). The four edits don't add up to the 1108 us of one expectation, nor come to the 1130 of the other. The second delta rule is 170.8 us, no shorter than with the turns apart or the seven rows alone (165.4 and 163.8), so these two seem to cure one wait; and TensorE waits 17.7 us for chunks from HBM there, where it waited 9.0 in the changed kernel. Why it does was not tried. The second keys and values of the first

```profile
475.00:687.00 212.00, 145.36 (x726) 92.77 (x725) 152.02 (x353) 116.75 (x195) 47.12 (x44) 0.86 0.59 196
```

and of the second:

```profile
475.00:685.00 210.00, 148.06 (x727) 93.56 (x726) 150.32 (x353) 86.81 (x172) 45.55 (x44) 0.85 0.61 198
```

23 loads fewer take 29.9 us off ScalarE's busy time, 1.30 us each, and 2 us off the stage, where 20 to 30 off the whole were expected if the loads stood in the chain: they stand beside it. ScalarE in the changed kernel, around a GELU:

```profile
598.58 1.28 ACT L709 ACT_TABLE_LOAD   x1
599.88 0.60 ACT L709 ACTIVATE kvb_e<-kvb_xb 128x512 f32<-128x512 f32 x1
600.49 1.28 ACT L1635 ACT_TABLE_LOAD   x1
601.79 0.20 ACT L1635 ACTIVATE px_gelu<-px_hid 128x2 f32<-128x2 f32 x1
```

**Taps in PSUM, turns apart and seven rows together.**

```diff
-stt(out=c, in0=y[:, j:j + width], scalar=taps[:, n, j:j + 1], in1=c, ...)
+stt(out=by(c) if j == TAPS - 2 else acc, ..., in1=acc, ...)
-        ... if stage in ("join32", "weights")]
+        ... if stage in ("mul32", "mul64", "join64", "take") and (c - c0) % 2]
-        pr.place(lasting + shared, pr.PAIR_SLOTS - len(pr.slot))
+        pr.place(lasting + shared + free, pr.PAIR_SLOTS - len(pr.slot))
```

> The changed kernel with the taps added up in PSUM (e7), turns apart (e3) and a ring of 7 rows (e4), the whole output made. e8 had the low part on VectorE and the search last instead of the first, and its ratio to the kernel before was 1.054. Both theories of the port expect the keys and values of the two halves at 164 and 217 us as in e7, the delta rule of the second at 155 to 170: ratio 1.045 to 1.06. None expects it below 1.

Measured: 1154.95 us, 1.0607 (1.0573 to 1.0642); stages 161.6, 216.5, 167.3. No better than the four edits, and again no shorter a delta rule than with one of its two edits alone.

**No first part, taps in PSUM**: the cheapest two halves to which turns could be added.

```diff
-        kv_phase(nc, k, io, 1, Region(...), None, None, pr)
+        kv_phase(nc, k, io, 1, Region(...), None, None)
-stt(out=c, in0=y[:, j:j + width], scalar=taps[:, n, j:j + 1], in1=c, ...)
+stt(out=by(c) if j == TAPS - 2 else acc, ..., in1=acc, ...)
```

> e2 (the experts of part 0 left out) with the taps added up in PSUM (e7): what the port costs in the two keys and values stages when no turn stands in them. If the blocked taps lie on the chain of a block (cast, low part, products, take, taps) also without turns, both stages lose 8 to 15 us: 175 to about 162 and 144 to about 133. If only the turns made them matter, the second stays within 4 us of 144, and the loss in e1 and e7 belongs to the turns.

Measured: 983.71 us, 0.9036 (0.8977 to 0.9096), stages 165.2, 133.8, 88.2, span 976.4. The taps' wait for GpSimd costs 10 us in each keys-and-values stage without turns too. From this kernel on, the 32 turns may cost (1083.3 − 976.4)/32 = 3.3 us each, all told, to break even. The cheapest seen cost 52/16 = 3.2 and 48/16 = 3.0, and those with the rows in place and nothing fetched. So no kernel of these beats the one before; 107 − 100 = some 7 us would be left for one that has all of it right, by this sum and by no run.

## Why the prediction was wrong, by its own steps

*First keys and values, 139 forecast, 176.6 measured.* The step that failed is the pitch of a block, "11.8 us a block becomes 5.9", and within it "the convolution's VectorE work per block halves too, 4 × 1.13/2 = 2.3 us [rows 3]". The 1.13 us is a mean over several forms; the taps of 1040 columns alone take 1302 ns, in the kernel before as in the group above. And three taps took 4.3 to 4.4 us beside GpSimd, not 1.7. From the first block's take at 65.8 us to the fifteenth's at 199.1 a block comes every 9.5 us on the mean, and every 8.2 with the taps in PSUM. With the low part on VectorE the stage falls to 164.0, with the taps in PSUM to 161.6 and 163.7, so some 13 to 15 of the 38 us are this. Some of the rest is seen but not tried alone: TensorE waits for normed tiles,

```profile
PE kva_xa L580 <- DVE kva_h L826: 15.3, 3, 7.0
```

three waits of 15.3 us together (longest 7.0); the first block is taken 15.4 us after the stage's start instead of about 10, and the tail is 28 to 31 us instead of 23.5. Together about 25 us above what was forecast for them; that they are costs of their own was only argued.

*Second keys and values, 200 forecast, 229.8 measured.* The step "7.1 + b" for a serial turn has the right shape: no table-load term, a chain through ScalarE and VectorE, searches in VectorE's sum. Its size was off. The taps were 1.7 us for three in it and are 4.0 on the mean (3 × 1.334), and blocks with a turn and a short third of a search come every 10.4 to 12.3 us instead of 8.8. Rows that come late, 10 us, stood nowhere in the sum (the 33 gathers "are covered").

*Second delta rule, 133 forecast, 197.9 measured*, the largest miss. The step that failed is "I take 28, near the serial end" for a pair of chunks. A pair from its first transpose to the next, on TensorE of the changed kernel:

```profile
771.25 1.12 PE L1309 MATMUL db_bx<-const_ident,kT 128*128 128x128 f32 x4 [11.12 <-ACT db_wT L1411]
...
816.41 0.90 PE L1309 MATMUL db_bx<-const_ident,kT 128*128 128x128 f32 x3 [10.74 <-ACT db_wT L1411]
```

45.2 us, above the 31 that the prediction held for fully serial, since that bound counted the engines' work and no arrival. The resident rows gave 151.0, and with the turns apart 137.6, close to the 133: the forecast was that of a kernel whose rows are always there and whose turns don't stand at the joins. GpSimd's sum was priced at "89, below 133" and is 91.08; what its rows show is not the sum but the order, since it waits for a free row (28.7 and 23.2 us above) with masks and decays behind it. The wait passes to VectorE through the shared port as well:

```profile
806.92 4.91 POOL L1253 TENSOR_TENSOR db_m<-db_a,const_between 128x512 f32<-128x512 f32 x4
...
811.79 1.89 POOL L1253 TENSOR_TENSOR db_state_decayed<-state,chunk_decay 128x1024 f32<-128x1024 f32 x1
...
808.03 6.73 DVE L1613 SCALAR_TENSOR_TENSOR ring<-ring,h1d 128x1024 f32<-128x1024 f32 x1 [4.99 <-DMA ring<-in_peer_uv,px_idx]
```

A dot of 1.22 us lasts from 808.03 to 814.76 while GpSimd makes masks and a decay one behind the other. Three of the 32 dots of this stage take 6.0 to 7.6 us; what that costs the stage was not tried.

*Last stage, 199 forecast, 217.0 measured.* "5 gathers of the second part are made in the mix, 59 remain" failed: GpSimd's first gather of that part is at 974.88, behind the barrier, and all 64 stand in this stage. 8 us until the DMA is full (the bias for the norm landed at 985.8, for one), 194 at a share of 0.98 where 64 × 3.11 = 199 was the price, 15 behind the last arrival, for which 14 were forecast.

*What held.* The norm (50 and 50.3). The mixes came below their forecast. A YB in column halves takes 8.8 us, where 7.5 were forecast and 14.00 stood before [rows 5]:

```profile
426.31 8.77 PE L1781 MATMUL mix_yb<-w_delta,mix_oT 128*64 128x512 f32 x32 [0.78 <-DVE mix_oT L1839]
```

So rival two fell; mixes and last stage together are 342 against 348. The table loads took next to no time of their own: the rows show 1.28 us for one and gaps of 0.02 us, and 23 loads fewer gave the stage 2 us. The Trainium skill's "ScalarE: Activation LUTs", What ACT_TABLE_LOAD costs, puts every switch to another set at about 2.66 us, with a drain in it. The trace disagrees, with its 1.28 us and no such gap.

*The rivals.* One (turns overlap, 1030): fell; nothing overlapped beyond what was assumed. Three (small transfers queue behind gathers, 1105): fell as a cause, though its sign, TensorE and ScalarE waiting for w_kv and chunks by over 16 us together, stood at its bound. Blocks of w_kv landed 4.0 us after their issue in the first half and 5.5 in the second, and ScalarE waited for one of them, 6.8 us. For chunks in the second delta rule TensorE waited 9.0 us, here first in the changed kernel, then in the one without the first part's gathers:

```profile
PE db_bt L1304 <- DMA db_zt<-z_skewed: 9.0, 2, 4.7
PE db_bt L1304 <- DMA db_zt<-z_skewed: 9.4, 2, 5.0
```

That is 15.8 us in all on core 5, and 14.0 to 17.2 on the eight cores. Without the gathers the two waits are 2.1 and 9.4, so the gathers account for some 4 of the 15.8. In the last stage the bias is 9.07 us of the chain, not held up by gathers but ahead of them. Four (no overlap, 1133), held at 0.03, named the mechanism nearest to what happened, "a ring of five rows empties each time": its 399 us for the two stages are 428 measured. It was priced as fetch plus work and left out the port, the placing and the handshake.

*The miss as a whole.* Of the prediction's own terms, two halves without turns come to 50 + 139 + 106 + 92 + 73 + 104 + 92 + 76 + 199 = 931 (104 is its 94 + 10, and 92 the delta rule of the first half), or 1130 with the hidden fetch put back: +47 over before, where the runs say +111. The turns were (200 − 104) + (133 − 92) = 137 us, where the runs say 194. So 64 us of the miss are the halving and 57 the turns (76 and 45 by the medians of the cores). The largest part of the halving is the second keys and values without any turn, 144.5 against 104, then the first with 174.9 against 139; the mixes came 24 under. With the turns as forecast the change would still have been slower, 111 + 137 − 199 = +49, and so it would with the halving as forecast, 47 + 194 − 199 = +42.

*What stays open*: about 25 us of the first keys and values, as told above, and what part of the stages' length the granted clock of 0.77 to 0.87 makes, where TensorE stands idle between blocks; in the projections, where it was busy 86.52 of 94.70 us, it was 0.97. No run isolated it. Nor is it known what the port costs in the second delta rule, or how much of the two bare halves could be won back but for the taps' 10 us in each.

## What to carry to other kernels

Cutting a stage in two to make room for an overlap is to be priced first and by itself, by a run that leaves the overlapped work out: here that one run gave +111 to +123 us, and the 199 us of hidden fetch were eaten almost wholly by 182 to 194 us of turns. A fetch from a ring is hidden only if the row's whole round trip (used, asked for, landed, multiplied) fits between two turns (rows that came late cost 37 to 47 us here), so count it from the engine that frees the row, not by DMA time. Before an elementwise operation goes to GpSimd, look for what VectorE runs in the same microseconds with two operands in SBUF.

## What the runs showed of the hardware that was not expected

A VectorE instruction with two SBUF operands of 512 columns takes 0.75 us alone and 2.73 to 2.94 us where it meets one of GpSimd's of 2.4 to 2.9 us; with its accumulator in PSUM it takes 0.755 beside the same instruction. Instructions of GpSimd that follow each other closely keep VectorE out through all of them (1.22 us became 6.73), and GpSimd is slowed too (2.39 to 2.74). The same move to GpSimd in the kernel before cost nothing (ratio 1.0017), for no tap fell into it.
